# A hybrid encoder layer on eight cores: earlier requests for the first rows, key halves of four rows, weight casts one place ahead

**Trace summary.** One profiled execution on the slowest core, in us unless ns is written; L12 is line 12 of the kernel. 1 busy time (PEld: TensorE's weight loads), 2 busy tenths in 40 slices (PEclk: granted clock), 3 DMA queues, 4 the chain that ended last, 5 costly groups with the idle time before them and its releaser, 6 DMA issues.

```text
span 2196.9 us, 36239 instructions; the slowest of 8 cores (2186.1 to 2196.9 us)
## 1 busy us (share of the span) xinstructions
PE 2145.6 (98%) x11210; PEld 1070.9 (49%) x11421; DVE 1490.9 (68%) x3139; ACT 985.3 (45%) x1690; POOL 945.4 (43%) x1577
## 2 busy tenths in 40 slices
PE   5999999899999999999999999999999999999998
PEld 2445445445454545454545577444444444444444
DVE  3576777365555556464646488888888888888773
ACT  4895533233242414142424456555555545554442
POOL 5245535242434343434333354444445454454443
PEclk9999999999999999999999999999999999999999
DMA  9999999994786868787896884112222211212102
GB/s 203 233 254 226 210 179 209 209 295 174 270 225 230 225 249 222 248 222 233 253 231 235 270 255 74 58 67 68 68 68 68 68 63 54 68 59 72 40 28 88
DMA packets 136424, 360.78 MB, mean 164 GB/s; under 512 B 38064, under 2 KB 70576, under 8 KB 115888
## 3 DMA queue, kind: packets, MB, share of 16 engines
q1 hardware_dynamic: 101104, 320.18, 45.8%
q0 software_dynamic: 35136, 38.28, 13.4%
HBM read 318.03 MB, written 94.63 MB: 188 GB/s over the span
## 4 chain that ended last, share of the span: by engine, by line
PE 91%; DMA 2%; DVE 2%; another core or an unknown queue 2%; issue 2%; POOL 1%; ACT 0%; SPq 0%; DVEq 0%; POOLq 0%; ACTq 0%
PE pb L850 30%; PE pb L900 27%; PE pb L930 13%; PE pb L843 13%; PE pb L940 2%; PE pb L857 1%; PE pb L864 1%; DMA rope<-sinT 1%; DMA wbuf<-wblk 1%; PE pb L1080 1%; PE pb L1097 1%; PE pb L1086 1%; PE pb L1083 1%; DMA T<-w_in 1%
## 5 line engine op out<-in xcount | busy, mean ns | idle before, releaser
L900 PE MATMUL pb<-HB,WUP 128*128 128x512 bf16 (+1 forms) x3120 | 657.2, 356 | 3.5 <-DVE acc L1558 0.9
L850 PE MATMUL pb<-hT,wbuf 128*128 128x512 bf16 x2237 | 521.1, 380 | 4.8 <-DVE tmp L1452 1.3
L1832 POOL TENSOR_TENSOR actT<-acc 128x128 bf16<-128x128 f32 x704 | 312.3, 475 | 439.1 <-DVE acc L1571 407.5
L1281 ACT ACTIVATE acc<-pb,cb,cw 128x512 f32<-128x512 f32 x352 | 273.0, 776 | 411.0 <-PE pb L900 411.0
L900 PEld LDWEIGHTS pb<-HB,WUP 128*128 128x128 bf16 x3168 | 308.8, 98 | 302.9 <-issue 2.6
L930 PE MATMUL pb<-WDN,actT 128*128 128x512 bf16 x1335 | 341.3, 380 | 1.5
L850 PEld LDWEIGHTS pb<-hT,wbuf 128*128 128x128 bf16 x2304 | 220.4, 98 | 232.0 <-issue 1.5
L1569 DVE SCALAR_TENSOR_TENSOR acc<-pb,cw,acc 128x510 f32<-128x510 f32 x308 | 230.5, 749 | 1.6
L1565 DVE SCALAR_TENSOR_TENSOR acc<-pb,cw,acc 128x511 f32<-128x511 f32 x308 | 228.0, 740 | 0.0
L930 PEld LDWEIGHTS pb<-WDN,actT 128*128 128x128 bf16 x1364 | 133.3, 98 | 160.9
L1564 DVE SCALAR_TENSOR_TENSOR acc<-edge,cw,acc 128x1 f32<-128x1 f32 x308 | 105.0, 341 | 126.8 <-ACT acc L1281 126.4
(11 more groups left out here) (180 smaller groups left out, 2946.7 us busy)
## 6 DMA issues: line engine op xcount, KB each, us to landing
wbuf<-wblk SPq DMA_DIRECT2D x115, 1024.0 KB, 9.3
xb<-x_scr SPq DMA_DIRECT2D x62, 512.0 KB, 4.1
out<-xb SPq DMA_DIRECT2D x31, 512.0 KB, 2.9
sg<-x SPq DMA_DIRECT2D x22, 512.0 KB, 16.9
wup_b<-w_up POOLq DMA_DIRECT2D x11, 1024.0 KB, 21.8
WUP<-wup_b SPq DMA_DIRECT2D x11, 1024.0 KB, 16.6
xr<-x SPq DMA_DIRECT2D x16, 512.0 KB, 8.6
yr<-x SPq DMA_DIRECT2D x16, 512.0 KB, 12.7
```

The source lines that it names most:

```text
L850: ins = e.matmul(bank(*key), lhsT=w[:, kb, (b % 4) * 128:(b % 4) * 128 + 128], rhs=rhs[:, kb, :], start=(kb == 0), stop=(kb == 7))
L900: ins = e.matmul(up_pair(K)[:, t * 512:t * 512 + 258] if j == 0 else up_bank(K), lhsT=WUP[ch // 4][:, kb, (ch % 4) * 128:(ch % 4) * 128 + ...
L1281: act(out=acc[2 * (p % 2) + half][:], in_=u, func=AF.Identity, bias=cb[:, ch:ch + 1], scale=cw[:, ch, tap:tap + 1])._wait_ge(f_up, K + 1). ...
L1832: ins = tt(out=actT[:, slot[j, i, c4][0], :], in0=acc[2 * (p % 2)][:, c4 // 2, r], in1=acc[2 * (p % 2) + 1][:, c4 // 2, r], op=ALU.mult)
```

**Starting point.**

| | before |
|---|---|
| time, median of 3 | 2189.51 us (lowest 2189.17) |
| the profiled execution | 2198.47 us, span of its slowest core 2196.9 us |
| busy: TensorE | 2145.6 us, 98% of the span |
| busy: VectorE, ScalarE, GpSimd | 68%, 45%, 43% |
| DMA | 360.78 MB moved, mean 164 GB/s |
| chain that ended last | PE 91%, DMA 2%, DVE 2%, another core or an unknown queue 2%, issue 2%, POOL 1% |

**Computes.**

```python
def reference(x, g_pre_mix, w_in, ...):
    h = _rmsnorm(x, g_pre_mix)
    proj = h @ w_in                                   # 1024 -> 7168
    q, k, v, g, u, sv, a_ret, a_sgu = jnp.split(proj, ...)
    y_ret = _retention_branch(q, k, v, g, ret_decay_logit, w_ret_o)   # rotary q, k; scans both ways over chunks
    y_sgu = _sgu_branch(u, sv, sgu_ln_g, sgu_ln_b, w_spatial, b_spatial, w_sgu_o)
    merged = jax.nn.sigmoid(a_ret) * y_ret + jax.nn.sigmoid(a_sgu) * y_sgu
    x = x + _rmsnorm(merged @ w_out, g_post_mix)
    h2 = _rmsnorm(x, g_pre_ffn)
    return x + _rmsnorm(_conv_gated_mlp(h2, w_up, conv_w, conv_b, w_down), g_post_ffn)

# in the retention, keys k and values v of each chunk, from the last chunk to the first (backward scan):
kv = jnp.einsum('bhnmd,bhnme->nbhde', k, v * zeta)    # then state = decay_c * state + kv_n
# in the spatial gating branch:
sv = _layernorm(jax.nn.gelu(sv), sgu_ln_g, sgu_ln_b)
mixed = jnp.einsum('gpq,bnqgc->bnpgc', w_spatial, svc) + b_spatial   # then y = u * mixed
```

**Modification.** Rows 3 to 7 of x and the angles are requested when row 0 has been normalised and no longer when the first half of the key weights has landed. Rows 0 to 3 have key products in two halves (before: rows 0 to 2), with the transpose of row 4 between the second halves. ScalarE squares and normalises each opening row in turn. GpSimd makes the roots of six rows ahead of the key sums (before: four). VectorE rotates the keys of a row four rows behind the scaling (before: three). One block (`Q`, index 2) is cast ahead of the rows after the opening, and each block after it has moved in CAST_R. VectorE's copy of the spatial product (bank `W1`) moves from just behind a key rotation to the end of the row before.

```diff
--- before.py
+++ after.py
@@ -33,7 +33,7 @@
 DNP = [0, 5, 11, 16, 22]
 FFN_CAST_AT = [4, 14]
 DN_AT = [0, 2, 4, 6]
-CAST_R = [8, 12, 15, 18, 21, 24, 26, 28, 29, 31]
+CAST_R = [10, 13, 15, 17, 19, 22, 24, 26, 28, 31]
 NSV = 2
 OPEN = 8
 LAG = 6
@@ -403,11 +403,12 @@
                 place(('H', r), ALL, v_hT, r + 1)
             for r in range(2):
                 place(('K', r), ALL, v_rm, r + 1)
-            place(('H', 2), ALL, v_hT, 3)
-            place(('K', 2), ALL, v_rm, 3)
-            for r in range(3, OPEN):
+            for r in range(2, 4):
                 place(('H', r), ALL, v_hT, r + 1)
-                if r > 3:
+                place(('K', r), ALL, v_rm, r + 1)
+            for r in range(4, OPEN):
+                place(('H', r), ALL, v_hT, r + 1)
+                if r > 4:
                     place(('K', r - 1), ALL, v_rm, r)
             place(('K', OPEN - 1), ALL, v_rm, OPEN)
             for r in range(OPEN):
@@ -569,7 +570,7 @@
                 e.dma_start(out=conf, in_=consts[:, :]).then_inc(d_const, 16)
                 load_x(1)
                 load_x(2)
-                e.wait_ge(d_kv[0], 16)
+                e.wait_ge(a_xn, 1)
                 load_x(3)
                 load_x(4)
                 load_cs(0)
@@ -962,15 +963,18 @@
                 e.wait_ge(d_kv[0], 16)
                 key_half(0, 0)
                 key_half(1, 0)
-                htrans(2)
-                key_half(2, 0)
+                for r in range(2, 4):
+                    htrans(r)
+                    key_half(r, 0)
                 e.wait_ge(d_kv[1], 16)
-                for r in range(3):
-                    key_half(r, 1)
-                for r in range(3, OPEN):
+                key_half(0, 1)
+                key_half(1, 1)
+                htrans(4)
+                key_half(2, 1)
+                key_half(3, 1)
+                for r in range(5, OPEN):
                     htrans(r)
-                    if r > 3:
-                        key_mm(r - 1)
+                    key_mm(r - 1)
                 key_mm(OPEN - 1)
                 e.wait_ge(d_kv[2], 16)
                 for r in range(OPEN):
@@ -1187,17 +1191,9 @@
                 e.wait_ge(d_const, 16)
                 act(out=lg[:], in_=lgt, func=AF.Exp, scale=-1.0).then_inc(s_aset, 1)
                 act(out=lg[:], in_=lg[:], func=AF.Ln)._wait_ge(s_vset, 1).then_inc(s_aset, 1)
-                square(1)
-                square(2)
-                normed(1)
-                normed(2)
-                square(3)
-                normed(3)
-                square(4)
-                for q in range(5, OPEN):
+                for q in range(1, OPEN):
                     square(q)
-                    normed(q - 1)
-                normed(OPEN - 1)
+                    normed(q)
                 e.wait_ge(s_vset, 2)
                 e.wait_ge(s_id, 1)
                 for h in range(4):
@@ -1494,12 +1490,12 @@
                 e.tensor_copy(out=identb[:], in_=idf).then_inc(s_id, 1)
                 e.tensor_scalar_add(out=lg[:], in0=lg[:], scalar1=1.0)._wait_ge(s_aset, 1).then_inc(s_vset, 1)
                 e.tensor_scalar_mul(out=lg[:], in0=lg[:], scalar1=-1.0)._wait_ge(s_aset, 2).then_inc(s_vset, 1)
-                for r in range(3):
+                for r in range(4):
                     ht(r)
-                for r in range(3, OPEN):
-                    key_rot(r - 3)
+                for r in range(4, OPEN):
+                    key_rot(r - 4)
                     ht(r)
-                for r in range(OPEN - 3, OPEN):
+                for r in range(OPEN - 4, OPEN):
                     key_rot(r)
                 e.wait_ge(s_aset, 4)
                 for m in range(OPEN - 1):
@@ -1510,9 +1506,6 @@
                 for r in range(OPEN, NCHUNK):
                     z_write(r - LAG - 2)
                     key_rot(r)
-                    if r == SETUP + 4:
-                        e.tensor_copy(out=CT[:, 0:4, :].rearrange("p g n -> p (g n)"), in_=bank('W1'))._wait_ge(
-                            s_pset, 2).then_inc(s_vset, 1)
                     if r == SETUP + 5:
                         spatial_bias(3)
                         spatial_bias(2)
@@ -1537,6 +1530,9 @@
                         e.tensor_copy(out=wspb, in_=wspf).then_inc(s_vset, 1)
                     if r < NCHUNK - 2:
                         ht(r + 2)
+                    if r == SETUP + 3:
+                        e.tensor_copy(out=CT[:, 0:4, :].rearrange("p g n -> p (g n)"), in_=bank('W1'))._wait_ge(
+                            s_pset, 2).then_inc(s_vset, 1)
                     z_stats(r - LAG - 1)
                 e.wait_ge(s_vset, 10)
                 for m in range(NCHUNK - LAG - 1, NCHUNK):
@@ -1780,17 +1776,20 @@
                        in1=zb[:, :].unsqueeze(2).to_broadcast([128, 4, 128]), op=ALU.mult)._wait_ge(
                            g_rot, 2 * r + 2).then_inc(g_kz, 1)
 
-                for q in range(4):
+                for q in range(6):
                     rstd(q)
                 for r in range(OPEN):
                     key_sum(r)
-                    if r + 4 < OPEN:
-                        rstd(r + 4)
+                    if r + 6 < OPEN:
+                        rstd(r + 6)
                 e.wait_ge(s_aset, 3)
                 for r in range(OPEN):
                     key_decay(r)
-                for q in range(OPEN, OPEN + 4):
-                    rstd(q)
+                rstd(OPEN)
+                rstd(OPEN + 1)
+                to_wbuf(NSV)
+                rstd(OPEN + 2)
+                rstd(OPEN + 3)
                 z_root(0)
                 for r in range(OPEN, NCHUNK):
                     if r + 4 < NCHUNK:
@@ -1798,7 +1797,7 @@
                     key_sum(r)
                     key_decay(r)
                     if r in CAST_R:
-                        b = NSV + CAST_R.index(r)
+                        b = NSV + 1 + CAST_R.index(r)
                         if b in (3, 4):
                             e.wait_ge(p_kv, 2 * OPEN)
                             e.wait_ge(d_h, 16 * 4)
@@ -1865,7 +1864,7 @@
                         tt(out=kz[:, c, :].rearrange("p (h d) -> p h d", h=4), in0=kc[:, c, :].rearrange("p (h d) -> p h d", h=4),
                            in1=zf[:, :].unsqueeze(2).to_broadcast([128, 4, 128]), op=ALU.mult).then_inc(g_kz, 1)
                     if j == 0:
-                        for b in range(NSV + len(CAST_R), len(BLK) - 2):
+                        for b in range(NSV + 1 + len(CAST_R), len(BLK) - 2):
                             to_scratch(b)
                         wo_load(1)
                     for h in range(4):
```

**Estimate beforehand.** The prediction took TensorE to bound the kernel, with its opening bound by the rows of x. It summed 5.5 (opening) + 1.1 (spatial copy) + 3 (weight wait) = 9.6 us, from 2189.5 to 2180 us, range 2172 to 2187.

**After the run.** Slower: a run takes 0.51% more time than it did.

| | before | changed |
|---|---|---|
| median | 2189.5 us | 2199.6 us (2197.0 to 2208.6, 6 runs) |
| ratio, 95% interval | | 1.0051 [1.0041, 1.0061] |
| the profiled execution | 2198.47 us | 2197.01 us |
| spans of its eight cores | 2186.1 to 2196.9 us | 2187.8 to 2195.5 us |

The account below looks back on a forecast made before the run.

Parts of the forecast that it names:

- the opening is bound by the rows of x: Opening: rows 3 to 7, requested at 9.2 us, bring the value products 5.5 us sooner (3 to 8), reaching the end almost whole.
- the first key product would move back: Opening: rows of x share the engines with key weights, delaying the first key product; four-row halves keep TensorE busy; no size.
- VectorE's copy for the spatial product frees 1.1 us: After the opening: TensorE's 1.1 us wait for VectorE's copy of the spatial product is removed by the copy's new place.
- the weight wait in the second sweep would shrink: Second sweep, first tile: casts one block sooner shorten the 6.1 us weight wait and its clock loss; 3 of 9.6 us counted.
- the casts' earlier places cost nothing where they land: Casts issued one block sooner: the sum counted them only within the 3 us second-sweep gain, with no cost term.
- The rival named beside the forecast: Opening and second sweep: x delays key halves, earlier casts crowd later rows, weight wait outgrows the gain; near 2194 us, no separate chance.

**Why the prediction was wrong.**

**The main cause.** The new places of the weight casts cost 15.2 us: the changed kernel took 2199.6 us, the same kernel with its casts put back 2184.5, measured side by side on one chip. That is more than all else in the change gives, 0.9975 of the kernel before or 5.5 us. Two things make up the 15 us. Block Q, cast at 70 us in place of 97, shares the DMA engines with the third set of angles, which then lands 18.5 us after its request; with the casts put back it landed after 12.1. TensorE waits 6.8 to 8.4 us on every core behind it in place of 0 to 3.6. With this block early and all other casts in their old rows the time was 1.0006 of before. The other casts, one every two rows in place of three from row 13 to row 19, raise the landing of value stores from 13.5 us to 30.6 and of rows of x from 16.9 to 31.9. ScalarE waits 19.8 us for value stores, and TensorE idles 4.9 us between 170 and 260 us on the profiled core, 0.5 to 4.9 on the eight. They took the ratio from 1.0006 to 1.0044.

**That the opening is bound by the rows of x, and that its gain passes on: right, undersized at the opening, and not passed on whole.** 5.5 us with a range of 3 to 8 was given for it. The value products began 8.0 us sooner in the mean of the cores (6.7 between the two profiled ones), at the end of the range. With the casts put back, the opening and the copy's new place together brought the kernel 5.5 us by the ratio and 5.2 by the medians, and the mean span of a core 6.1 us. There the value products began 8.2 us sooner in the mean; 8.2 + 1.1, less a mean of 2.0 us that the cores then waited for the angles, makes 7.3. The clock may be a part of what is missing: from 85 to 100 us, around that wait, it was granted at 0.89 of full speed on the slowest core. The rest isn't settled.

**That the first key product would move back: wrong, and harmless.** It moved from 15.35 us to 13.95, and on all eight cores from 14.88 to 16.13 us to 13.78 to 14.48, as ScalarE normalised row 1 at 11.69 and no longer at 13.27 behind the square of row 2. The weights had landed by then on seven cores, and the eighth waited 0.49 us for them. In the traces with the same opening this wait reached 1.13 us.

**That VectorE's copy for the spatial product frees 1.1 us: right.** TensorE's wait for this copy is on every core of the profile before, and on none with the copy moved.

**That the weight wait in the second sweep would shrink, worth 3 us: the step that failed.** The wait did go; the changed kernel's stretch from 400 to 450 us is busy for 50.00 us at full clock where before had 43.65 at 0.93. But this was no gain beside a kernel of 2189.5 us. The 6.1 us stood in one execution, which took 2198.47 us against that median, and there on cores 0 and 6, which had spans of 2196.9 and 2196.8 us. Four cores waited 1.5 to 2.9 us and two not at all, one of which, core 5, had 2186.1. In a later series of measurements, in which the kernel before took 2189.3 us, no core was above 2188.8, so there was hardly such a wait in them; this is argued from the spans, as no trace of them was taken. And the kernel with its casts put back to the old rows, at 2184.5 us, has no such wait on any core and is busy for 50.00 us of the same stretch. In another series of measurements the kernel before took 2199.2 us, with cores from 2185.5 to 2200.3 as in the profiled execution. There the changed kernel with its old casts, at 2195.7 us, had weight waits up to 4.9 us, and with the packed casts there were none. So the term is there where the kernel runs as it did in its profile, and it was taken off a time that didn't hold it. That the profiled execution was 9 us longer than the median stood in the table of before.

**That the casts' earlier places cost nothing where they land: the same step, and the larger error.** The sum had the casts as a gain alone, read at the place of their use past 400 us, and put their cost at nothing where they would go, 70 to 100 us and 160 to 260 us; the runs showed 15.2 us. There the DMA engines were hardly free before (engines' busy time, clock, DMA share, GB/s):

```profile
60.00:70.00 10.00, 9.95 (x53) 5.14 (x53) 3.08 (x8) 5.10 (x9) 0.00 (x0) 1.00 0.56 148
...
170.00:300.00 130.00, 128.19 (x696) 64.20 (x708) 89.91 (x181) 71.27 (x116) 59.51 (x95) 1.00 1.06 217
```

The share was 1.01 to 1.04 from 70 to 100 us and 1.06 from 170 to 300, with little left for a cast that takes 24 us to land. The slack of 0.56 from 60 to 70 us was filled by the sooner opening itself: with the casts put back that stretch is at 1.09. The rival named beside the forecast, earlier casts crowding later rows and ending near 2194, had this part of the mechanism and not the size; it expected the loss to come out at the weights, and it came out at the angles and the stores.

**Where the packed casts get their size.** The mean span of the cores rose from 2187.6 us with block Q alone early to 2192.1 with all casts moved, 4.5 us, but the kernel's time by 8.3. The spans lay between 2184.9 and 2190.1 us with block Q alone early and between 2186.3 and 2200.2 with all casts moved, and the slowest core counts.

By the Trainium skill, page "DMA: Bandwidth & Descriptors", section "Issuing engines are not separate DMA queues", DMAs started by the scalar, sync or gpsimd engine run on the same 16 engines and interleave. The trace agrees: with the cast in GpSimd's queue, that queue's share rose from 6.8 to 28.2% and SyncE's fell from 95.8 to 77.1% from 76 to 98 us. By the section "Queues, rings and completion order" of the same page of the Trainium skill each DMA engine goes round between the queue rows that have work, a packet at a time. That would fit the angles' 18.5 us in place of 12.1; no run here shows the packets' order itself.

**What to carry to other kernels.**

Before a transfer is moved ahead, read the DMA share of the stretch where it will go and name the small transfer there that the next engine waits for; a place that was harmless at its use can be dear at its issue. Take a wait for a gain only if the execution that shows it is as long as the median: a wait of 6.1 us in an execution 9 us over the median of 2189.5 was worth nothing beside that median. A change of several parts is best priced part by part, as here some 5 us of gain were hidden under 15 us of loss.

**What the runs showed of the hardware.**

A request of SyncE can itself take long: from 166 us on, in the changed kernel, single issues took up to 8.82 us (the store of the transposed rows at 185.84), where most take 0.3 to 0.6 (before, the longest there was 3.2). On the eight cores of that execution the same store took from 0.98 to 9.58 us to issue. As SyncE issues in program order, each such issue also puts off all that stands behind it: the next request, for a row of x, went out at 194.75. With only block Q early, the `rb_scr` stores of the same stretch (170 to 260 us) took 0.3 to 0.9 us to issue; in the changed kernel up to 8.01.

After an idle time TensorE's clock was lower: from 85 to 100 us, with 8.1 us of idle, the granted clock is 0.77 of full speed as a mean of the stretch, between its levels of 2.4 and 1.2 GHz, and it was 1.00 from 70 to 85 us. The value products that follow a 3.0 us wait at 218.6 us took 5.30 us for 16 where 3.62 is usual. The idle time understates what a wait costs.
